# A decoder's odd attention layer: scores earlier in each head, last head's attention inside the output projection, final norm split over two engines

## The diff under test

It reorders the odd layer so that a head's scores are computed in the middle of its own v unit, its transpose of v in its gate unit, and its softmax, transposes and values follow in the next head's first two units. The 16th head's transpose and values go into the first output unit (after k steps 3 and 10); the first two output units run their first 15 k steps and take the 16th, which needs the last head, afterwards. The last output unit adds all its products into one 256-column bank, so VectorE adds the bank to `x` directly; its square goes to TensorE without passing through `acc`. During the output units ScalarE writes x times the final norm's gain to `store`; after the norm VectorE multiplies groups of 2, 4, 4, 4 and 2 tiles by the norm, each sent by one DMA. The removed bodies are those of the listing above and are left out here.

```diff
+OUT_GROUPS = [slice(0, 2), slice(2, 6), slice(6, 10), slice(10, 14), slice(14, 16)]
...
-            with sp.Fori(0, KT) as m:
-                sp.wait_ge(out_tile, m + 1)
-                sp.dma_start(t["out"][:, m, :], x[:, m, :]).then_inc(out_sem, 16)
-            sp.wait_ge(out_sem, 16 * KT)
+            for n, tiles in enumerate(OUT_GROUPS):
+                sp.wait_ge(out_tile, n + 1)
+                sp.dma_start(t["out"][:, tiles, :], x[:, tiles, :]).then_inc(out_sem, 16)
+            sp.wait_ge(out_sem, 16 * len(OUT_GROUPS))
...
@@ TensorE
+            def odd_turn_p(n):
+                turn_p(n + HEADS["odd"], 0)
+            def odd_values(n):
+                values(n + HEADS["odd"], ps_o[:, 0:SEQ], v_tokens, n + OUTS["odd"])
+            def odd_scores(n):
+                scores(store[:, S_Q, :], store[:, S_K, :], ps_s[0], n + (QS["odd"] + 1), (n + SCORES["odd"],))
+            def odd_turn_v(n):
+                turn_v(n + VTS["odd"], store[:, S_V, :], 0)
+            def odd_head(i, trail):
+                u = i * RING + BASE["odd"]
+                unit(u, 0, h, (lambda: odd_turn_p(i - 1),) if trail else (), None if trail else (h_done, KT * 6))
+                if not trail:
+                    token_norm(5)
+                unit(u + 1, 1, h, early=(lambda: odd_values(i - 1),) if trail else ())
+                unit(u + 2, 2, h, (lambda: odd_scores(i),))
+                unit(u + 3, 3, h, (lambda: odd_turn_v(i),))
+            odd_head(0, False)
+            with pe.Fori(1, C_HEADS) as i:
+                odd_head(i, True)
+            b, n = BASE["odd_out"], C_HEADS - 1
+            def odd_out_step(j, k):
+                at = slice(k * P, (k + 1) * P)
+                pe.matmul(unit_bank[j][:, :], w_head[:, j, at], act[:, k, :], start=k == 0, stop=False)
+                return pe.matmul(unit_bank[j][:, 0:SEQ], w_tail[:, j, at], act[:, k, 0:SEQ],
+                                 start=False, stop=k == KT - 1)
+            for j in range(2):
+                pe.wait_ge(tail_done, b + j + 1)
+                pe.wait_ge(bank_free, b + j - 1)
+                for k in range(KT - 1):
+                    pe.wait_ge(act_done, ACTS["odd"] + k + 1)
+                    odd_out_step(j, k)
+                    if j == 0 and k == 3:
+                        odd_turn_p(n)
+                    if j == 0 and k == 10:
+                        odd_values(n)
+            pe.wait_ge(act_done, READY["odd_out"])
+            for j in range(2):
+                odd_out_step(j, KT - 1).then_inc(unit_done, 1)
+            for j in range(2, RING):
+                unit(b + j, j, act)
+            with pe.Fori(1, UNITS["odd_out"] // RING - 1) as i:
                 for j in range(RING):
+                    unit(i * RING + (b + j), j, act)
+            for j in range(RING - 1):
+                unit(b + KT - RING + j, j, act)
+            def last_unit(u, slot):
+                bank = unit_bank[slot % 2]
+                pe.wait_ge(tail_done, u + 1)
+                pe.wait_ge(bank_free, u - 1)
+                for k in range(KT):
+                    at = slice(k * P, (k + 1) * P)
+                    pe.matmul(bank[:, 0:SEQ], w_head[:, slot, at], act[:, k, 0:SEQ], start=k == 0, stop=False)
+                    pe.matmul(bank[:, 0:SEQ], w_head[:, slot, at], act[:, k, SEQ:2 * SEQ], start=False, stop=False)
+                    last = pe.matmul(bank[:, 0:SEQ], w_tail[:, slot, at], act[:, k, 0:SEQ],
+                                     start=False, stop=k == KT - 1)
+                    if k == KT - 2:
+                        pe.wait_ge(acc_done, KT * 6 - 1)
+                        pe.matmul(ps_norm[:, 0:SEQ], ones[:, :], acc[:, :], start=True, stop=False)
+                last.then_inc(unit_done, 1)
+            last_unit(b + KT - 1, RING - 1)
+            pe.wait_ge(sq_done, KT * 6)
+            pe.matmul(ps_norm[:, 0:SEQ], ones[:, :], sq[:, :], start=False, stop=True).then_inc(ss_done, 1)
...
@@ ScalarE
+            def odd_head(i, trail):
+                u = i * RING + BASE["odd"]
+                split(u + LEAD, LEAD)
                 if trail:
+                    gate_tanh(i - 1 + GATES["odd"], S_G)
+                    copy_pt(i - 1 + HEADS["odd"])
+                lo_half(u, 0)
+                step(u + 1, 1)
+                step(u + 2, 2)
+                split(u + (3 + LEAD), 3 + LEAD)
+                exps(i + SCORES["odd"], 0)
+                copy_vt(i + VTS["odd"], store[:, S_VT, :])
+                lo_half(u + 3, 3)
             token_norm(5)
+            odd_head(0, False)
+            repeat(a, 1, C_HEADS, lambda i: odd_head(i, True))
+            def closing():
+                b, n = BASE["odd_out"], KT * FINALS.index("odd_out")
+                def finished(i, j):
+                    square(i * RING + (n + j), i * RING + j)
+                    a.activation(store[:, i * RING + j, :], x[:, i * RING + j, :], ACT.Copy,
+                                 scale=col(gains, G_FINAL, i * RING + j)).then_inc(out_scaled, 1)
+                def body(i):
+                    for j in range(RING):
+                        lo_half(i * RING + (b + j), j)
+                        split(i * RING + (b + j + 1 + LEAD), j + 1 + LEAD)
+                        finished(i, j)
+                split(b + LEAD, LEAD)
+                gate_tanh(C_HEADS - 1 + GATES["odd"], S_G)
+                a.preload_act_table_set(LN_EXP)
+                copy_pt(C_HEADS - 1 + HEADS["odd"])
+                a.wait_ge(act_done, READY["odd_out"])
+                repeat(a, 0, KT // RING - 1, body)
+                for j in range(RING - 1):
+                    lo_half(b + KT - RING + j, j)
+                    finished(KT // RING - 1, j)
+                finished(KT // RING - 1, RING - 1)
+            closing()
             token_norm(6)
...
@@ VectorE
+            def odd_unit(i, j, skip=False):
+                u = i * RING + (BASE["odd"] + j)
+                v.wait_ge(tail_done, u + LEAD)
+                product(u, j)
+                if j == 0:
+                    link(scaled(store[:, S_Q, :], HD2 ** -0.5))
+                elif j == 1:
+                    scaled(store[:, S_K, :]).then_inc(q_done, 1)
+                else:
+                    scaled(store[:, S_V if j == 2 else S_G, :]).then_inc(vt_in if j == 2 else gate_in, 1)
+                if not skip:
+                    tail(u + LEAD, j + LEAD)
+            def odd_output(n):
+                v.wait_ge(gate_th, n + (GATES["odd"] + 1))
+                gated(S_TH, S_G)
+                v.wait_ge(o_mm, n + (HEADS["odd"] + 1))
+                v.scalar_tensor_tensor(store[:, S_Y, :], ps_o[:, 0:SEQ], 0.5, store[:, S_G, :],
+                                       ALU.mult, ALU.mult).then_inc(o_read, 1)
+                v.wait_ge(o_read, n + (OUTS["odd"] + 1))
+                split_act(n, store[:, S_Y, :]).then_inc(act_done, 1)
+            def odd_head(i, trail):
+                odd_unit(i, 0)
                 if trail:
+                    odd_output(i - 1)
+                odd_unit(i, 1)
+                front(i + SCORES["odd"], 0, dist, col(slopes, i + B_HEADS), extra=True, freed=i + HEADS["odd"])
+                odd_unit(i, 2)
+                back(i + SCORES["odd"], 0)
+                odd_unit(i, 3)
             token_norm(5)
+            odd_head(0, False)
+            repeat(v, 1, C_HEADS, lambda i: odd_head(i, True), chain)
+            def closing():
+                b, n = BASE["odd_out"], KT * FINALS.index("odd_out")
+                def body(i):
+                    for j in range(RING):
+                        u, m = i * RING + (b + j), i * RING + j
+                        if not known(i) or i or j:
+                            tail(u + LEAD, j + LEAD)
+                        product(u, j)
+                        v.tensor_tensor(x[:, m, :], x[:, m, :], prod[:, :], ALU.add).then_inc(x_done, 1)
+                        v.wait_ge(x_done, m + (n + 1))
+                        accumulate(m + n, known(m) and m == 0)
+                tail(b + LEAD, LEAD)
+                odd_output(C_HEADS - 1)
+                repeat(v, 0, KT // RING - 1, body, chain)
+                for j in range(RING - 1):
+                    m = KT - RING + j
+                    if m + LEAD < KT:
+                        tail(b + m + LEAD, j + LEAD)
+                    product(b + m, j)
+                    v.tensor_tensor(x[:, m, :], x[:, m, :], prod[:, :], ALU.add).then_inc(x_done, 1)
+                    v.wait_ge(x_done, n + m + 1)
+                    accumulate(n + m, False)
+                v.wait_ge(unit_done, b + KT)
+                v.tensor_tensor(x[:, KT - 1, :], x[:, KT - 1, :], unit_bank[1][:, 0:SEQ], ALU.add).then_inc(x_done, 1)
+            closing()
             token_norm(6)
+            for tiles in OUT_GROUPS:
+                v.wait_ge(out_scaled, tiles.stop)
+                v.tensor_tensor(x[:, tiles, :], store[:, tiles, :],
```

(37 more changed lines are left out.)

## The computation

```python
u = rms_norm(h, ln_odd_g[i])
proj = jnp.einsum('bsd,de->bse', u, w_in_odd[i])          # 2048 -> 4 x 2048
qc, kc, vc, gate = jnp.split(proj, odd_splits, axis=-1)   # 16 heads of 128
...
for window, dil in C_PATTERNS:                            # ((128, 1), (512, 4), (2048, 16))
    o, l = dilated_window_attention(qc, kc, vc, dil, window // (2 * dil), slopes_c)
    ...
yc = jnp.sum(wts[..., None].astype(vc.dtype) * jnp.stack(outs, axis=0), axis=0)
y = yc.reshape(b, s, C_WIDTH) * jax.nn.silu(gate)
h = h + jnp.einsum('bse,ed->bsd', y, w_out_odd[i])        # 2048 -> 2048
...
return rms_norm(h, final_norm_g)   # y = h * rsqrt(mean(h * h) + eps), times g
```

## The kernel as it stood

| | |
|---|---|
| runs | median 3245.12 us (3237.54 to 3246.34, 3 runs) |
| profiled execution | 3241.82 us, its span 3240.0 us |
| TensorE matmul | 3139.2 us busy (97%) |
| VectorE | 2320.9 us busy (72%) |
| ScalarE | 1655.4 us busy (51%) |
| `tail` on VectorE, 128x2048 (L1187) | 2240 ns each |
| `lo_half` (L810), `product` (L1193), both 128x256 | 378 ns, 424 ns each |
| load of 1024 KB (L231), from issue to landing | 4.8 us |
| store of 128 KB (L265), from issue to landing | 1.7 us |

### Profiler output for the unedited kernel

How to read it: one execution, slowest core, us unless ns; L and a number is a source line. 1 busy time by engine, 2 the same in 40 slices (tenths; PEclk the granted TensorE clock), 3 DMA queues, 4 the chain that set the end, 5 groups by cost and what they waited for, 6 DMA issues and landing times.

```text
span 3240.0 us, 52960 instructions
## 1 busy us (share of the span) xinstructions
PE 3139.2 (97%) x18904; PEld 2782.8 (86%) x18904; DVE 2320.9 (72%) x3626; ACT 1655.4 (51%) x2188; POOL 13.5 (0%) x20
## 2 busy tenths in 40 slices
PE   8999999999999999899999999999899999999987
PEld 7988888888888899788888888888798888888876
DVE  6877885786687777778767866877576666666665
ACT  5664554554455466645545544554445654444443
POOL 1000000000000000000000000000000000000000
PEclk9999999999999999999999999999999999999998
DMA  5335555555555444455555555555434445454443
GB/s 206 121 119 179 196 193 182 191 185 186 190 189 187 163 173 166 153 180 193 189 187 187 189 183 193 185 186 194 161 125 162 156 156 182 156 180 168 168 154 119
DMA packets 83066, 561.50 MB, mean 173 GB/s; under 512 B 9729, under 2 KB 12801, under 8 KB 15873
## 3 DMA queue, kind: packets, MB, share of 16 engines
q1 hardware_dynamic: 82944, 559.87, 49.0%
HBM read 557.73 MB, written 2.10 MB: 173 GB/s over the span
## 4 chain that ended last, share of the span: by engine, by line
PE 73%; DVE 11%; DMA 8%; ACT 4%; issue 4%; DVEq 1%; SPq 0%; ACTq 0%
PE unit L278 42%; PE unit L281 22%; DVE w_tail L1187 5%; ACT w_head L803 2%; DMA raw<-in_even_b 1%; DMA raw<-in_lru_out 1%; PE unit L493 1%; DMA raw<-in_lru_y 1%; DMA raw<-in_even_out 1%; DMA raw<-in_lru_x 1%; PE unit L495 1%; PE unit L494 1%; DMA raw<-in_wo 1%; DVE prod L1193 1%; ACT lo L810 1%
## 5 line engine op out<-in xcount | busy, mean ns | idle before, releaser
L803 ACT ACTIVATE w_head<-raw 128x2048 fp32r<-128x2048 f32 (+1 forms) x540 | 1013.8, 1877 | 643.1 <-DMA raw<-in_up 200.8
L1187 DVE TENSOR_TENSOR w_tail<-raw,w_head 128x2048 fp32r<-128x2048 f32 (+1 forms) x540 | 1209.7, 2240 | 50.2 <-ACT w_head L803 40.4
L278 PE MATMUL unit<-h,w_head 128*128 128x512 f32 x4912 | 1197.6, 392 | 3.1 <-DVE h L1210 2.7
L278 PEld LDWEIGHTS unit<-h,w_head 128*128 128x128 f32 x4912 | 904.1, 189 | 180.6 <-DVE h L1210 4.0
L281 PE MATMUL unit<-h,w_tail 128*128 128x256 f32 x4912 | 669.4, 285 | 0.0
L281 PEld LDWEIGHTS unit<-h,w_tail 128*128 128x128 f32 x4912 | 637.5, 192 | 22.4 <-issue 2.7
L278 PE MATMUL unit<-act,w_head 128*128 128x512 f32 x2464 | 607.0, 394 | 12.0 <-DVE prod L1193 6.4
L1193 DVE TENSOR_TENSOR prod<-unit,lo 128x256 f32<-128x256 f32 x468 | 198.3, 424 | 586.6 <-ACT lo L810 583.4
L278 PEld LDWEIGHTS unit<-act,w_head 128*128 128x128 f32 x2464 | 455.7, 189 | 106.4 <-DVE act L1204 7.4
L281 PE MATMUL unit<-act,w_tail 128*128 128x256 f32 x2464 | 337.0, 283 | 0.0
L281 PEld LDWEIGHTS unit<-act,w_tail 128*128 128x128 f32 x2464 | 323.4, 191 | 11.6
(11 more groups left out here) (250 smaller groups left out, 2240.1 us busy)
## 6 DMA issues: line engine op xcount, KB each, us to landing
raw<-in_up SPq DMA_DIRECT2D x192, 1024.0 KB, 4.8
raw<-in_down SPq DMA_DIRECT2D x96, 1024.0 KB, 4.8
raw<-in_odd SPq DMA_DIRECT2D x64, 1024.0 KB, 4.8
raw<-in_even_b SPq DMA_DIRECT2D x32, 1024.0 KB, 4.8
raw<-in_attn SPq DMA_DIRECT2D x24, 1024.0 KB, 4.9
raw<-in_wo SPq DMA_DIRECT2D x16, 1024.0 KB, 4.8
raw<-in_lru_x SPq DMA_DIRECT2D x16, 1024.0 KB, 4.8
raw<-in_lru_y SPq DMA_DIRECT2D x16, 1024.0 KB, 4.9
```

Of the source, the lines that this page charges most:

```text
L278: pe.matmul(bank[:, :], w_head[:, slot, k * P:(k + 1) * P], src[:, k, :], start=k == 0, stop=False)
L803: a.activation(w_head[:, slot, 0:width], raw[:, r, 0:width], ACT.Copy).then_inc(head_done, 1)
L1187: v.tensor_tensor(w_tail[:, slot, 0:width], raw[:, slot % 2, 0:width], w_head[:, slot, 0:width].bitcast(F32), ALU.subtract).then_inc(tail_ ...
```

## Timing with the edit

Change in run time: -0.43%.

The changed kernel takes 3230.23 us (median of 5 runs, 3224.15 to 3230.97), the one before 3243.76 us (median of 5, 3237.54 to 3246.34). The ratio is 0.9957 with a 95% interval of 0.9942 to 0.9971: 13.5 us faster, or between about 9 and 19 us.

What follows compares the result with a forecast made beforehand. TensorE was taken to bound the kernel almost everywhere, 97% busy. Gains of 11 us (last odd head), 0.8 us (into the norm) and 6.5 us (final stores) made 18.3 us off 3245.1, about 3227 us, range 3217 to 3237 us.

Steps and rivals of the forecast that it cites:

- the two places: TensorE idle or slow at the last odd head (11 us) and at the kernel's end (0.8 and 6.5 us).
- the 15 looped heads: Odd layer's loop: TensorE already busy throughout, so the new order was expected neither to gain nor to lose.
- The slow clock: After the last odd head's wait, granted clock 0.51: slowed matmul groups were to lose some 1.5 us less.
- The 17 groups: Matmul groups slowed by the lower clock at the last odd head, to lose some 1.5 us less.
- The feared stall: Rival: late tails stall TensorE some 1.9 us in each of 15 heads, 28.5 us, giving 3255 us; chance of slower 0.04.
- the gap: Between the last odd head's scores and the output matmuls: about 9.5 of 11.1 us go, plus 1.5 of slow clock: 11.
- the attention's own 1.6 us of matmul: At the last odd head, only about 1.6 us of attention matmul was to stay between scores and output units.
- the slack of a softmax: In the odd layer's looped heads, each softmax was said to have about a unit's time of slack.
- The stores: From the first final multiplication to the span's end: five stores cut 15.7 us to 9, so 6.5 us go.
- The shorter chain into the norm: After the last unit, `lo_half` (0.38), `product` (0.42) and the addition to `acc` (about 0.42) leave; net 0.8 us.
- the longer last unit: Last output unit: three narrow matmuls per step were to cost about 0.5 us.

## Review

### Why the prediction was right in its sign and range and high in its gain

**The main cause.** The kernel became 13.5 us faster (3243.76 to 3230.23 us) for two reasons that add. The end shrank because SyncE issues five large stores and not 16 small ones in a loop: from the first final multiplication to the end it took 15.67 us before and 8.19 after, and with the loop of 16 stores put back alone it took 15.88 us again. And TensorE no longer stands before the output projection: it waited 7.78 us there for the last head's softmax, and then ran at the lower of its two clock levels (granted clock 0.51). With the new odd layer alone the stretch from the layer's first matmul to the end fell by 7.7 us, with the new end alone by 10.3 us, and with both by 16.4. In each of these three about 1 us is scatter, from a unit in unchanged code that was slow in the traced execution of the kernel before; with the new end alone another 0.5 us is.

**Right: the two places, and that the loop is nearly neutral.** The prediction said that only TensorE's gap after the last head and the end could pay, and that the 15 looped heads neither gain nor lose. One head takes 24.66 to 24.68 us after and 24.64 before, from scores to scores, and the first 25.12, in all 0.9 us lost. The slow clock was sized right too: it was to cost 1.5 us, and the first output unit took 7.30 us before, its first k steps at the lower level, where the next took 5.57. (The 17 groups that the prediction counts as slowed are 17 single matmuls, 8 of them the last head's own.) The feared stall of about 1.9 us in each head did not come, though VectorE now waits for a head's values between the q and k units.

**Wrong: the gap was to give 11 us, and the part ahead of the last output unit gave 7.8, of which 1.1 are the scatter.** The step that failed is that only the attention's own 1.6 us of matmul would stay. It was argued from the slack of a softmax; the copy between the last head's transposes and its values was not followed through ScalarE's order. There it stood behind a weight split that waited 2.52 us for its DMA and took 1.92, a tanh of 0.40 and a table load of 1.28 us. The copy began 4.6 us after the transposes were done, and TensorE, through with the 11 k steps that the program puts ahead of the values, stood 2.80 us. The first two output units also end together now, and the third waits 0.73 us for a bank. With the 0.9 us of the loop these waits make 4.4 us, which is about what the forecast of 11 us has above the 6.7 that are left without the scatter. With the copy moved ahead of the split, and nothing else changed, the first wait vanished, and the stretch up to the last output unit fell from 488.4 to 485.2 us. Its gain became 11.0 us, 9.9 without the scatter, so that the agreement with the forecast is in part luck. The time was then 3225.53 us, 18.6 us less than before.

TensorE's own order may have its share in the 2.80 us: 19 further k steps of the first two output units, 4 of the first and 15 of the second, do not need the last head, and stand behind its values. At about 0.355 us each, as the steps of these units take in the trace, they are an estimated 6.7 us of work, and the second unit's weights were ready at 3124.31 us, before the wait began at 3125.1. A later place for the values was not run.

In the changed kernel the copy's input lay ready at 3122.61 us; ScalarE stood idle for the DMA of the split until 3123.70, and made the copy only after the split, the tanh and the load, at 3127.23. The Trainium skill's page "TensorE: Matmul & The Clock Gate" ("Architectural detail: the array is 16× 32×32, not 1× 128×128") says that ScalarE's queue is strictly first in, first out. The trace agrees: nothing passed the waiting split.

**Sizes at the end.** The stores were put at 6.5 us and gave 7.48: the estimate was 9 us from the first multiplication on, and it took 8.19. The shorter chain into the norm, less the longer last unit, was put at 0.8 us and gave 1.09: the chain gave 1.39 and not 1.3, the unit cost 0.62 and not 0.5, and 0.32 us came off between the norm's matmul and the first multiplication, which the prediction had left out. So the end was 1.3 us better than forecast, which hides a part of the miss at the gap: the two places were to give 18.3 us and gave 16.4.

A store of 512 KB landed in 2.8 us here and one of 128 KB, a quarter of it, in 1.7. The Trainium skill's page "DMA: Bandwidth & Descriptors" ("Measured (HBM→SBUF, 128 partitions, SWDGE, issued from GpSimd)") advises to batch transfers into large ones, from figures for loads that GpSimd issues. The trace agrees in direction for these stores that SyncE issues. In the old loop the issues lay 0.86 us apart while the DMA engines' share was 0.39, so it was the issues that counted and not the bytes. The row of one issue is 0.34 us long, and whether 16 stores without the loop would be issued faster was not run.

**What the traces do not settle.** The changed stretch gained 16.4 us in the two profiled executions, 15.2 without the slow unit, and the medians 13.5. In that unit, the second of the odd layer, the head matmuls took 6.42 us before and 5.19 after, with granted clocks of 0.83 and 0.91 from 2720 to 2740 us; all five other traced executions have 0.91 there. The code ahead of the odd layer is the same in all kernels, yet it ended anywhere from 2716.4 to 2723.1 us in six traced executions, earliest in that of the kernel before, which at 3241.82 us was also 2 us faster than its median. Scatter of that size can cover the difference; whether the new program also lengthens the unchanged layers a little was not separated from it.

### What to carry to other kernels

When a dependent chain is hidden inside other work, follow each of its links through the order of the engine that runs it: one link behind an instruction that waits for a DMA gave 2.80 us of the hidden time back here. Where the last thing a kernel does is to store its result, count the issues before the bytes, and compare the issuing engine's row with the computing engine's. And measure a change of this size from the point where the programs differ, since the code ahead of it scattered by 6.7 us here, half the gain. A trace of one execution can be off inside that stretch too, here by 1.1 us, which only a look at unchanged parts in several traces shows.

### What was not expected of the hardware

- Unchanged code ahead of the odd layer ended at 2716.4, 2718.7, 2719.5, 2719.6, 2721.2 and 2723.1 us in six executions, a spread of 6.7 us; the last step of the first norm's correction on VectorE already began between 28.3 and 31.8 us.
- A store of 512 KB landed in 2.8 us and one of 256 KB in 2.5, so five overlapping stores moved 2 MB in 8.19 us from the first multiplication on, where 16 of 128 KB, each landing in 1.7 us, needed 15.67.
- Three 256-column matmuls in each k step of the last unit, in place of one of 512 and one of 256, cost little: from the unit's first matmul to the first instruction on its result it took 6.39 us (3209.60 to 3215.99), with a norm matmul among them, and 5.77 before (3212.53 to 3218.30).
